# Attention units of 128 keys set between the weight chunks of the query and output projections

### What does this kernel compute?

```python
CHUNK = 64; HEAD_DIM = 64; N_Q_HEADS = 32; N_KV_HEADS = 8; GROUPS = 4; WINDOW_CHUNKS = 2
q = (h @ wq).reshape(b, s, N_KV_HEADS, GROUPS, HEAD_DIM)
k = (h @ wk).reshape(b, s, N_KV_HEADS, HEAD_DIM)
v = (h @ wv).reshape(b, s, N_KV_HEADS, HEAD_DIM)
q = apply_partial_rotary(q, ...)
k = apply_partial_rotary(k, ...)
qc = q.reshape(b, n_chunks, CHUNK, N_KV_HEADS, GROUPS, HEAD_DIM)
kb = chunk_band(k)      # keys of the chunk before and of the own chunk: 128 keys
vb = chunk_band(v)
scores = einsum("bcqngd,bcknd->bngcqk", qc, kb) * scale
scores = where(valid, scores, -inf)          # chunk 0 has no chunk before it
m = maximum(max(scores, -1), sink)
p = exp(scores - m)
probs = p / (sum(p, -1) + exp(sink - m))
out = einsum("bngcqk,bcknd->bcqngd", probs, vb)
y = out.reshape(b, s, N_Q_HEADS * HEAD_DIM) @ wo
x = layer_norm(ALPHA * x + y, ...)
# then a gated ConvFFN, a Conformer convolution module and a second ConvFFN
```

### Which lines change?

A unit now covers 128 keys per chunk of 64 queries: the scores of the lower and the upper 64 queries of a tile go to the two halves of a bank's partitions, each against its own 128 keys, so no mask is left. Chunk 0, which has no chunk before it, multiplies its own keys twice; `key_weight` halves the sum of its exponentials, and the value rows of the missing chunk are zeros. `v_shift` is a copy of the values moved by 64 rows, made by two transfers. Scores and turned probabilities have one bank per unit (banks 4 to 7), the scaling goes into the exponential, the four normalising instructions of a unit are one, and the copy of the turned probabilities moves from ScalarE to VectorE. The keys are turned after chunk 3 of the first half of `wq`. The queries of that half and eight units go between chunks 0 to 15 of the second half of `wq`; the other queries and eight units go between chunks 0 to 11 of the first half of `wo`. Each engine's program is laid out in slots of one chunk (three times two) and a step of three different units. The `wo` chunks wait only for the heads that they multiply (`HEADS`).

```diff
+        UNITS = [(2 * i + e, t) for i in range(NKV // 2) for t in range(TT) for e in range(2)]
+        BLOCKS = (0, 2, 1, 3)
+        CORE = TURN["wq"] * RING + KD
+        def in_half(h, u):
+            return HALF_UNITS * h <= u < HALF_UNITS * (h + 1)
+        def slots(h):
+            at_, found = 2, []
+            for i in range(HALF_UNITS + (3, 2)[h]):
+                n = 2 if h == 0 and i in (1, 3, 5) else 1
+                found.append((HALF_UNITS * h + i, list(range(at_, at_ + n))))
+                at_ += n
+            return found
+        HEADS = [TT * (k // 2 // 2 * 2) + TT + k // 2 % 2 + 1 if k % 2 == 0 else 0 for k in range(KD)]
...
+            pool.wait_ge(v_copied, TT)
+            pool.wait_ge(qk_turned, TT)
+            nc.gpsimd.memset(v_shift[0:CHUNK, 0], 0.0).then_inc(v_zeros, 1)
+            pool.dma_start(v_shift[CHUNK:P], v_tok[0:CHUNK]).then_inc(v_shifted, 16)
+            pool.dma_start(v_shift[0:CHUNK, 1], v_tok[CHUNK:P, 0]).then_inc(v_shifted, 16)
...
             def exps(u):
-                t = UNITS[u][1]
-                p = probs[:, u % AB, :, keys(t)]
                 sm = smalls[:, u % AB]
                 a.wait_ge(neg_max, u + 1)
+                if u >= AB:
+                    a.wait_ge(pT_turned, u + 1 - AB)
                 for g in range(GR):
-                    nc.scalar.activation(p[:, g], p[:, g], ACT.Exp, bias=sm[:, 2, g:g + 1],
+                    nc.scalar.activation(probs[:, u % AB, g], ps[:, 4 + u % 2, g * P:(g + 1) * P], ACT.Exp,
+                                         bias=sm[:, 2, g:g + 1], scale=SCALE,
                                          accum_out=sm[:, 4, g:g + 1]).then_inc(exp_done, 1)
+                a.wait_ge(sink_shift, u + 1)
                 nc.scalar.activation(sm[:, 5], sm[:, 3], ACT.Exp).then_inc(exp_done, 1)
...
+            at_ = CORE
+            for h in range(2):
+                start = CORE + h * KD
+                his(at_, start + 3)
+                for b in range(4):
+                    q_out(h, b)
+                his(start + 3, start + 4)
+                q_turned_out(h, 0)
+                his(start + 4, start + 5)
+                for m in range(1, 4):
+                    q_turned_out(h, m)
+                at_ = start + 5
+                for u, chunks in slots(h):
+                    if in_half(h, u - 3):
+                        heads_out(u - 3)
+                    if in_half(h, u - 1):
+                        exps(u - 1)
+                    his(at_, start + chunks[-1] + 4)
+                    at_ = start + chunks[-1] + 4
+            heads_out(len(UNITS) - 1)
+            his(at_, CORE + 2 * KD)
...
+            def peak(u):
...
+                sm, heads = smalls[:, u % AB], slice(n * GR, (n + 1) * GR)
                 v.wait_ge(sc_done, u + 1)
                 if u >= AB:
...
+                    v.wait_ge(norm_done, u + 1 - AB)
+                nc.vector.tensor_reduce(sm[:, 0], ps[:, 4 + u % 2, :].rearrange("p (g k) -> p g k", g=GR), AX.X, ALU.max
+                                        ).then_inc(mx_done, 1)
+                v.wait_ge(mx_done, u + 1)
+                nc.vector.scalar_tensor_tensor(out=sm[:, 2], in0=sm[:, 0], scalar=-SCALE, in1=neg_sink[:, heads],
+                                               op0=ALU.mult, op1=ALU.min).then_inc(neg_max, 1)
+                v.wait_ge(neg_max, u + 1)
+                nc.vector.tensor_tensor(sm[:, 3], sink[:, heads], sm[:, 2], ALU.add).then_inc(sink_shift, 1)
...
             def normalise(u):
-                n, t = UNITS[u]
                 sm = smalls[:, u % AB]
                 v.wait_ge(exp_done, 5 * (u + 1))
-                nc.vector.tensor_tensor(sm[:, 6], sm[:, 4], sm[:, 5], ALU.add).then_inc(den_step, 1)
+                if UNITS[u][1] == 0:
+                    nc.vector.scalar_tensor_tensor(out=sm[:, 6], in0=sm[:, 4], scalar=key_weight[:], in1=sm[:, 5],
+                                                   op0=ALU.mult, op1=ALU.add).then_inc(den_step, 1)
+                else:
+                    nc.vector.tensor_tensor(sm[:, 6], sm[:, 4], sm[:, 5], ALU.add).then_inc(den_step, 1)
                 v.wait_ge(den_step, 2 * u + 1)
                 nc.vector.reciprocal(sm[:, 7], sm[:, 6]).then_inc(den_step, 1)
                 v.wait_ge(den_step, 2 * u + 2)
-                for g in range(GR):
-                    p = probs[:, u % AB, g, keys(t)]
-                    nc.vector.tensor_scalar(p, p, sm[:, 7, g:g + 1], None, ALU.mult).then_inc(norm_done, 1)
+                p = probs[:, u % AB]
+                nc.vector.tensor_tensor(p, p, sm[:, 7].unsqueeze(2).broadcast_to([P, GR, P]), ALU.mult
+                                        ).then_inc(norm_done, 1)
+            def turned_out(u):
+                v.wait_ge(pT_turned, u + 1)
+                if u >= 2:
+                    v.wait_ge(o_done, u - 1)
+                nc.vector.tensor_copy(probsT[:, u % 2], ps[:, 6, :].rearrange("p (g q) -> p g q", g=GR)
+                                      ).then_inc(pT_ready, 1)
...
+            v.wait_ge(sinks_negated, 1)
+            v.wait_ge(weights_made, 2)
+            at_ = CORE
+            for h in range(2):
+                start = CORE + h * KD
+                los(at_, start + 3)
+                q_rot(h, 0)
+                q_rot(h, 1)
+                los(start + 3, start + 4)
+                q_rot(h, 2)
+                q_rot(h, 3)
+                at_ = start + 4
+                for u, chunks in slots(h):
+                    if in_half(h, u - 1):
+                        peak(u - 1)
+                    if in_half(h, u - 2):
+                        normalise(u - 2)
+                    los(at_, start + chunks[-1] + 3)
+                    at_ = start + chunks[-1] + 3
+                    if in_half(h, u - 2):
+                        turned_out(u - 2)
+                    if in_half(h, u - 3):
+                        heads_low(u - 3)
+            heads_low(len(UNITS) - 1)
+            los(at_, CORE + 2 * KD)
...
+            def turn_queries(h, m):
+                tok, i = BLOCKS[m] // 2, 2 * h + BLOCKS[m] % 2
+                pe.wait_ge(rotated, TT + 4 * h + m + 1)
+                if h == 0:
+                    pe.wait_ge(qk_ready, TT)
+                elif m < 2:
+                    pe.wait_ge(exp_done, 5 * HALF_UNITS)
+                else:
+                    pe.wait_ge((pT_ready, o_lo)[m - 2], HALF_UNITS)
+                for j in range(4):
+                    mm = nc.tensor.transpose(ps[:, 4 + m, j * P:(j + 1) * P],
+                                             q_tok[:, tok, i, j].rearrange("p e d -> p (e d)"), ident[:])
+                mm.then_inc(qk_turned, 1)
...
+            def key_range(i, e, t, upper):
+                at_ = t * P - CHUNK + CHUNK * upper
+                if at_ < 0:
+                    return kT[64 * e:64 * e + 64, i, 0:CHUNK].unsqueeze(1).broadcast_to([HD, 2, CHUNK])
+                return kT[64 * e:64 * e + 64, i, at_:at_ + P].rearrange("p (a k) -> p a k", a=2)
...
             def score(u):
                 n, t = UNITS[u]
                 e, i = n % 2, n // 2
+                if u % HALF_UNITS == 0:
+                    pe.wait_ge(qk_ready, TT + 4 * (u // HALF_UNITS + 1))
                 if u >= 2:
-                    pe.wait_ge(sc_masked, u - 1)
-                o = psum_scores(u)
+                    pe.wait_ge(exp_done, 5 * (u - 1))
                 for g in range(GR):
-                    mm = nc.tensor.matmul(o[:, g, :], qT[64 * e:64 * e + 64, i * GR + g, t * P:(t + 1) * P],
-                                          kT[64 * e:64 * e + 64, i, keys(t)], start=True, stop=True)
+                    for upper in range(2):
+                        o = ps[64 * upper:64 * upper + 64, 4 + u % 2, g * P:(g + 1) * P]
+                        at_ = t * P + CHUNK * upper
+                        mm = nc.tensor.matmul(o.rearrange("p (a k) -> p a k", a=2),
+                                              qT[64 * e:64 * e + 64, i * GR + g, at_:at_ + CHUNK],
+                                              key_range(i, e, t, upper), start=True, stop=True)
                 mm.then_inc(sc_done, 1)
             def turn_probs(u):
-                t = UNITS[u][1]
-                pe.wait_ge(norm_done, GR * (u + 1))
+                pe.wait_ge(norm_done, u + 1)
                 if u >= 1:
                     pe.wait_ge(pT_ready, u)
-                pt = ps[:, 4:5 + t, :].rearrange("p b (g q) -> p (b g) q", q=P)
                 for g in range(GR):
-                    for kb in range(t + 1):
-                        mm = nc.tensor.transpose(pt[:, g * (t + 1) + kb, :],
-                                                 probs[:, u % AB, g, kb * P:(kb + 1) * P], ident[:])
+                    mm = nc.tensor.transpose(ps[:, 6, g * P:(g + 1) * P], probs[:, u % AB, g], ident[:])
                 mm.then_inc(pT_turned, 1)
             def values(u):
                 n, t = UNITS[u]
+                if u == 0:
```

(222 more changed lines are left out.)

43 lines of the change are left out of this document (8 added, 35 removed).

### What does the profiler show before the change?

One profiled execution on the slowest core, in us unless ns is written; L12 is line 12 of the kernel. 1 busy time (PEld: TensorE's weight loads), 2 busy tenths in 40 slices (PEclk: granted clock), 3 DMA queues, 4 the chain that ended last, 5 costly groups with the idle time before them and its releaser, 6 DMA issues.

```text
span 2153.3 us, 34105 instructions
## 1 busy us (share of the span) xinstructions
PE 2094.4 (97%) x10794; PEld 1790.7 (83%) x10794; DVE 1484.7 (69%) x2387; ACT 892.7 (41%) x1149; POOL 21.2 (1%) x29
## 2 busy tenths in 40 slices
PE   8999999999999999999999998999999999999996
PEld 6877778888888888888788887788888888888885
DVE  5458467767777677454589998777777776774545
ACT  4446445444444444343200015454444444443433
POOL 1000000000000000000000000000000000000002
PEclk9996999999999999999999999999999999999998
DMA  7550346565665657555644415455666656576553
GB/s 241 187 171 1 118 156 186 177 202 177 199 186 183 200 176 234 203 191 192 224 157 157 157 44 186 162 178 177 202 185 188 192 182 198 176 247 231 194 192 111
DMA packets 313132, 383.22 MB, mean 178 GB/s; under 512 B 23087, under 2 KB 236127, under 8 KB 312017
## 3 DMA queue, kind: packets, MB, share of 16 engines
q1 hardware_dynamic: 311552, 373.38, 54.5%
q0 software_dynamic: 1232, 6.95, 0.9%
q10 hardware_dynamic: 288, 2.10, 0.2%
HBM read 380.24 MB, written 2.10 MB: 178 GB/s over the span
## 4 chain that ended last, share of the span: by engine, by line
PE 93%; DVE 5%; ACT 1%; DMA 0%; issue 0%; SPq 0%; DVEq 0%; ACTq 0%
PE ps L313 30%; PE ps L309 15%; PE ps L242 11%; PE ps L244 11%; PE ps L243 11%; PE ps L1457 10%; PE ps L1375 1%; PE ps L279 1%; PE ps L277 1%; PE ps L278 1%; PE ps L1387 1%; PE ps L1400 1%; DMA x<-in_x_dram 0%; PE ps L625 0%; DVE stats L553 0%; DVE x L547 0%
## 5 line engine op out<-in xcount | busy, mean ns | idle before, releaser
L212 DVE TENSOR_TENSOR w_lo<-raw,w_hi 128x1024 fp32r<-128x1024 f32 x640 | 780.9, 1223 | 534.5 <-ACT w_hi L207 527.1
L313 PE MATMUL ps<-xT,w_hi 128*128 128x512 f32 x2816 | 967.2, 394 | 0.6 <-DVE xT L654 0.6
L207 ACT ACTIVATE w_hi<-raw 128x1024 fp32r<-128x1024 f32 x640 | 675.9, 1059 | 682.1 <-PE ps L244 374.9
L309 PE MATMUL ps<-xT,w_lo 128*128 128x256 f32 x2816 | 754.1, 278 | 0.0
L313 PEld LDWEIGHTS ps<-xT,w_hi 128*128 128x128 f32 x2816 | 517.3, 188 | 107.9 <-DVE xT L654 1.4
L309 PEld LDWEIGHTS ps<-xT,w_lo 128*128 128x128 f32 x2816 | 529.7, 188 | 15.6
L242 PE MATMUL ps<-w_hi,hT 128*128 128x512 f32 x832 | 325.2, 391 | 4.1 <-DVE hT L1279 2.7
L244 PE MATMUL ps<-w_hi,hT 128*128 128x512 f32 x832 | 324.6, 390 | 0.0
L243 PE MATMUL ps<-w_lo,hT 128*128 128x512 f32 x832 | 324.6, 390 | 0.0
L242 PEld LDWEIGHTS ps<-w_hi,hT 128*128 128x128 f32 x832 | 156.8, 188 | 37.7 <-issue 4.9
L244 PEld LDWEIGHTS ps<-w_hi,hT 128*128 128x128 f32 x832 | 156.6, 188 | 32.6
(11 more groups left out here) (152 smaller groups left out, 1363.2 us busy)
## 6 DMA issues: line engine op xcount, KB each, us to landing
raw<-in_ffn_w_up_dram SPq DMA_DIRECT2D x704, 256.0 KB, 3.2
raw<-in_ffn_w_down_dram SPq DMA_DIRECT2D x352, 256.0 KB, 2.9
raw<-in_attn_wq_dram SPq DMA_DIRECT2D x64, 256.0 KB, 2.9
raw<-in_attn_wo_dram SPq DMA_DIRECT2D x64, 256.0 KB, 2.9
in_even<-in_conv_w_in_dram SPq DMA_DIRECT2D x64, 256.0 KB, 3.5
in_odd<-in_conv_w_in_dram SPq DMA_DIRECT2D x64, 256.0 KB, 3.9
raw<-in_conv_w_out_dram SPq DMA_DIRECT2D x64, 256.0 KB, 3.1
raw<-in_attn_wk_dram SPq DMA_DIRECT2D x16, 256.0 KB, 6.3
```

What stands on the lines that cost most here:

```text
L207: nc.scalar.activation(w_hi[:, slot, :], raw[:, slot, :], ACT.Copy).then_inc(hi_ready, 1)
L212: v.tensor_tensor(w_lo[:, slot, :], raw[:, slot, :], w_hi[:, slot, :].bitcast(F32), ALU.subtract).then_inc(lo_ready, 1)
L309: nc.tensor.matmul(ps[:, bank, 0:T], wl, xT[:, k, 0:T], start=False, stop=False, skip_group_check=True)
L313: mm = nc.tensor.matmul(ps[:, bank, :], wh, xT[:, k, :], start=(k == 0), stop=(k == KD - 1), skip_group_check=True)
```

### How long did it take before?

| | before |
|---|---|
| time, median of 3 (lowest to highest) | 2150.67 us (2149.35 to 2155.02) |
| profiled execution: time, span | 2155.05 us, 2153.3 us |
| TensorE (PE) busy | 2094.4 us, 97% of the span |
| VectorE (DVE) busy | 1484.7 us, 69% |
| ScalarE (ACT) busy | 892.7 us, 41% |
| mean granted TensorE clock | 0.982 |
| chain that ended last, by engine | PE 93%, DVE 5%, ACT 1% |
| low part of a chunk (L212, DVE), mean of 640 | 1223 ns |
| high part of a chunk (L207, ACT), mean of 640 | 1059 ns |

### What was expected?

TensorE was taken to bound the weight chunks around attention; 87 us chunks + 45 us attention + 12 us waits made 144 us instead of 169, 25 us less, giving 2126 us, range 2110 to 2141 us.

### Did it help?

Run time went down by 1.4%.

The kernel with the change takes 2123.36 us (median of 4; 2121.99 to 2126.01), the kernel before, on the same chips, 2152.85 us (2149.35 to 2160.19). The ratio is 0.9856, with a 95% interval of 0.9838 to 0.9874: 29.5 us less by the medians.

A forecast was written before the change was run, and what follows sets the result against it.

The forecast's parts named there:

- The stretch is 87 us of chunks plus attention's own TensorE time plus waits: Weight chunks and attention together: 32 chunks at about 2.7 us, 87 + 45 + 12 = 144 us instead of 169.
- Attention's own TensorE time, 45 us: TensorE's attention work beside the chunks: 2.4 us a unit, 39 us for 16, plus 6 us for turning the queries.
- Waits, 12 us: Allowance within the stretch for rotations at the head of both halves, slots with a late chain, and the last heads.
- VectorE has 4.3 to 4.5 us in a slot and stays behind TensorE: In an attention slot with one chunk, VectorE's work was put at 4.3 to 4.5 us against TensorE's 5.1 us.
- The clock stays full, because chunks fill the gaps: In the stretch holding attention, granted clock expected to stay full; before, at least 27.00 us of attention ran at 0.50.
- Slower, if the three engines' queues run in lock step: Rival: 21 slots take 9 us each, low clock returns, stretch over 180 us, kernel about 2165 us; slower by over 0.3%: 0.03.

### Why the prediction came out right, and which terms were off

The kernel went from 2152.85 to 2123.36 us; the forecast was 2126 us, within 2110 to 2141.

The main cause is that weight chunks now stand between the units of attention. They keep TensorE's granted clock at 1.00 and cover the time that a unit's softmax takes on VectorE and ScalarE. With the same units and buffers but no chunk between the units, the kernel took 2169.65 us, 46.3 us more than with them, and 14 us more than the kernel before took beside it (ratio 1.0068). With the chunks taken out between the units of the second half alone it took 2146.57 us, 23.2 us more, half of that loss. At least 22.2 of the 46.3 us are the clock.

How the gain over the kernel before divides is less well shown. The stretch from the second half of the query projection to the end of the output projection's first half shrank by 32.8 us. TensorE's idle time in it fell by only 5.8 us, from 12.45 to 6.67. The rest is an estimate from timelines. At full clock the 16 old units had some 48 us of TensorE work (2.34 us in the first tile, 3.66 in the second, with 192 keys), the new ones have 34.4. Turning took 5.1 us, now 3.2, as the keys are turned earlier. The 53 us of the old work took 69.02 us, because half of attention ran at a clock of 0.50: 16 us are the clock. That makes 6 + 14 + 2 + 16 us less 5 us of new short steps, 33 us. The smaller units thus count once chunks stand between them, since TensorE then sets the length; no run put the old units between chunks, so this part isn't shown by itself.

- *The stretch is 87 us of chunks plus attention's own TensorE time plus waits.* The form held, since TensorE sets the length: with every score product made twice TensorE had 13.9 us more work and the kernel took 13.1 us longer; with the maximum taken twice VectorE had 11 us more and it took 0.6 us longer. The stretch came to 135.95 us where 144 were forecast. That the time still fell within 2.6 us of the forecast is in part luck: behind the stretch the profiled kernel after took 2.4 us longer than the one before, and the medians of the kernel before vary by 3 us between groups of runs.
- *Attention's own TensorE time, 45 us.* Mis-sized, it is 37.6 us. A unit takes 2.15 us (0.53 transposes, 1.02 scores, 0.60 values), 34.4 us for 16, and turning the queries 3.2 us (4 transposes in 0.36 us and 12 in 1.23 us, twice) instead of 6. The new score products were put at 1.1 to 1.5 us and take 1.02. The old ones were read as 1.50 us at full clock; that row lies across a rise of the clock from 0.50 to 1.00, and rows wholly at 1.00 show 1.16 us for the old four products and 1.09 for the new eight. The Trainium skill says in "TensorE: Matmul & The Clock Gate", section "Part 3: Packing small matmuls — row/col tiling", that products on different tiles of the array run concurrently. The trace agrees in direction: eight products of 64 queries, two and two on different halves of the output's partitions, take about as long as four of 128 queries on as many keys did, 1.09 against 1.16 us. No run separates the tiling from the narrower weights.
- *Waits, 12 us.* Too high: TensorE's waits inside the stretch sum to 6.7 us, 0.18 us in most slots and 1.2 us in the four slots without scores. Neither turning nor rotating the queries made TensorE stand, as each half's chunks 0 and 1 covered them. The rest, 136 less 87, 37.6 and 6.7, is 4.7 us of short steps where TensorE changes from one kind of product to another; the sum had no term for them.
- *VectorE has 4.3 to 4.5 us in a slot and stays behind TensorE.* Right: some 4.25 of 5.25 us, with a wait of 1.00 us.
- *The clock stays full, because chunks fill the gaps.* Right, and worth more than the forecast told. It named 27 us at a granted clock of 0.50 in the kernel before but gave it no price of its own. When the kernel with no chunks between units got useless products in TensorE's waits, its clock went from 0.50 to 1.00 and its time from 2169.65 to 2147.50 us. So at least 22.2 of the 46.3 us are the clock, and up to 24.1 us are the exposed chain. The kernel before the change ran for some 41 us at 0.50. The levels are 1.2 and 2.4 GHz. The Trainium skill, "TensorE: Matmul & The Clock Gate", section "What's actually happening", has the throttled state as the default, which activity releases. The runs agree in part: with no chunks between units the clock fell from 1.00 to 0.50 during the 3.3 us that TensorE waited behind the first scores of each group of units, and it did not fall once products filled the waits. But in the kernel before TensorE was recorded busy for 26.78 of 27.00 us with small products and the clock stayed at 0.50, so being busy did not release it there.
- *Slower, if the three engines' queues run in lock step.* It did not come. With chunks between them the slots took 5.25 us, not 9. Its time was also summed too low: 21 slots of 9 us and the 8 chunks outside the slots, 22 us, make 211 us, 42 us above the old stretch, so some 2193 us and not 2165.

What stays open is in which shares the new units, with no chunk between them, are 14 us slower than the old attention. By the timelines their two groups of eight take 43.2 us each from first score to last value product (114.2 to 157.4 and 205.4 to 248.6 us), 86.4 us together, against 73.8 us for the old 16 in one group (155.73 to 229.54). The low clock is enough to explain it: by the mean clocks they ran for some 90 us at 0.50, the kernel before for some 41. With the waits filled and the clock at 1.00 each group took 33.8 us (114.56 to 148.38 in the first), which is less than the old attention. Filling and emptying the chain twice may add to it; one group instead of two was not tried.

### What carries over to other kernels?

Work that waits on a chain through other engines should be laid between dense products that do not depend on it: here a unit took 5.2 us at the low clock with no chunk in it, and 5.25 us at full clock with a chunk of 2.7 us. Price the low clock apart from the waits, since small products with gaps pay both. And find out which engine sets the slot before trimming: doubling an operation that is safe to repeat shows it at once.

### What did the runs show of the hardware that was not expected?

- Useless products made a kernel faster: with no chunks between the units, 120 products of 256 columns in each half took 22.2 us off its time (2169.65 to 2147.50 us), and the granted clock stayed at 1.00.
- The low clock needs no idle engine: in the kernel with no chunks between units TensorE was busy for 11.59 of 15.00 us at a clock of 0.50 in one stretch, and the kernel before the change was busy for 26.78 of 27.00 us at 0.50. With the waits filled, 14.26 of 15.00 us busy went with 1.00.
- A duration can lie across a rise of the clock: in the kernel before, the four score products of a unit on 128 keys took 1.50 us where the clock rose from 0.50 to 1.00 within them, and 1.16 us at 1.00.
